# A retention layer in float32: one weight split between the two halves of the rotation, and one between the late tiles of x

## The reference, cut to the layer that the change touches

The model has two blocks of two layers each; the second layer of the first block mixes with retention. `h` has 528 rows (16 meta tokens and 512), of which the first 16 are not needed behind this layer.

## Time and profile before

| what | value |
|---|---|
| median of 3 runs | 3146.03 us |
| the profiled execution's own time | 3142.84 us |
| its span | 3141.0 us |
| PE busy | 2915.9 us (93%) |
| DVE busy | 1404.7 us (45%) |
| ACT busy | 921.8 us (29%) |
| POOL busy | 608.2 us (19%) |
| share of PE in the chain that ended last | 84% |
| share of DVE in that chain | 6% |
| granted TensorE clock, mean | 0.963 |

### The profile page before, as it was taken

One profiled execution on the slowest core, in us unless ns is written; L12 is line 12 of the kernel. 1 busy time (PEld: TensorE's weight loads), 2 busy tenths in 40 slices (PEclk: granted clock), 3 DMA queues, 4 the chain that ended last, 5 costly groups with the idle time before them and its releaser, 6 DMA issues.

```text
span 3141.0 us, 42538 instructions
## 1 busy us (share of the span) xinstructions
PE 2915.9 (93%) x17578; PEld 2259.1 (72%) x17578; DVE 1404.7 (45%) x2488; ACT 921.8 (29%) x1715; POOL 608.2 (19%) x532
## 2 busy tenths in 40 slices
PE   8999999999999999999999898888699997998885
PEld 7659999998888778888787555555577775555553
DVE  5634323343454543233444453323588844533334
ACT  4543313232223333132322121111335821211112
POOL 1404101120111121012100352222000002522220
PEclk9999999999999999999999899999899998999998
DMA  4012232221222222322235899999622138999996
GB/s 141 27 55 68 95 95 81 95 91 63 79 81 71 68 73 92 104 94 94 81 98 214 323 414 415 417 416 415 252 81 74 54 112 353 413 414 417 416 416 270
DMA packets 239097, 599.25 MB, mean 191 GB/s; under 512 B 32617, under 2 KB 177508, under 8 KB 189742
## 3 DMA queue, kind: packets, MB, share of 16 engines
q1 hardware_dynamic: 214500, 568.43, 47.5%
q0 software_dynamic: 23904, 27.90, 2.7%
q10 hardware_dynamic: 490, 0.08, 0.0%
HBM read 606.69 MB, written 39.89 MB: 206 GB/s over the span
## 4 chain that ended last, share of the span: by engine, by line
PE 84%; DVE 6%; DMA 4%; issue 3%; ACT 2%; SPq 1%; POOL 1%; ACTq 0%; DVEq 0%; POOLq 0%
PE ps L101 79%; PE ps L104 5%; DMA sb_arena<-in_exp_w_dram 2%; DVE sb_tmpA L118 1%; DMA sb_wx<-in_exp_w_dram 1%; DVE sb_arena L126 1%; DVE sb_arena L118 1%; DVE sb_ws L118 1%; SPq L144 1%; POOL sb_arena L118 0%; DVE sb_tmpA L129 0%; ACT sb_arena L112 0%; DMA sb_arena<-x_rows,sb_smallu 0%; DMA sb_arena<-y_rows 0%; ACT sb_hs L108 0%
## 5 line engine op out<-in xcount | busy, mean ns | idle before, releaser
L101 PE MATMUL ps<-sb_hs,sb_ws 128*128 128x264 f32 (+1 forms) x6384 | 1106.4, 335 | 17.1 <-ACT sb_hs L108 7.5
L101 PEld LDWEIGHTS ps<-sb_hs,sb_ws 128*128 128x128 f32 x6384 | 971.3, 190 | 147.6 <-issue 16.5
L118 DVE TENSOR_TENSOR sb_ws<-sb_ring,sb_ws 128x1024 fp32r<-128x1024 f32 x279 | 370.6, 1333 | 425.6 <-ACT sb_ws L112 425.2
L112 ACT CAST sb_ws<-sb_ring 128x1024 fp32r<-128x1024 f32 x279 | 290.8, 1046 | 333.7 <-PE ps L101 318.1
L101 PE MATMUL ps<-sb_arena 128*64 128x256 f32 (+18 forms) x1652 | 355.6, 431 | 32.4 <-issue 25.6
L101 PE MATMUL ps<-sb_br,sb_ws 128*128 128x264 f32 (+1 forms) x2304 | 367.4, 321 | 0.0
L101 PEld LDWEIGHTS ps<-sb_br,sb_ws 128*128 128x128 f32 x2304 | 332.4, 188 | 34.2 <-issue 0.5
L101 PEld LDWEIGHTS ps<-sb_arena 128*64 128x64 f32 (+6 forms) x1652 | 203.4, 163 | 136.4 <-issue 74.9
L101 PE MATMUL ps<-sb_ring,sb_arena 128*64 128x256 f32 (+2 forms) x1506 | 275.9, 443 | 21.7 <-issue 19.0
L108 ACT ACTIVATE sb_arena<-ps 64x256 f32<-64x256 f32 (+6 forms) x192 | 76.1, 407 | 743.3 <-PE ps L101 718.9
L118 DVE TENSOR_TENSOR sb_arena<-sb_arena,ps 64x256 f32<-64x256 f32 (+1 forms) x160 | 66.4, 423 | 490.8 <-ACT sb_arena L108 441.4
(11 more groups left out here) (199 smaller groups left out, 2596.2 us busy)
## 6 DMA issues: line engine op xcount, KB each, us to landing
sb_ring<-in_exp_w_dram SPq DMA_DIRECT2D x113, 1024.0 KB
sb_hx<-in_exp_w_dram SPq DMA_DIRECT2D x92, 1024.0 KB
sb_arena<-in_exp_w_dram SPq DMA_DIRECT2D x66, 1024.0 KB
sb_wx<-in_exp_w_dram SPq DMA_DIRECT2D x66, 1024.0 KB
sb_ring<-in_mlp_w_dram SPq DMA_DIRECT2D x64, 1024.0 KB
sb_hT<-in_exp_w_dram SPq DMA_DIRECT2D x47, 1024.0 KB
sb_ring<-in_od_w_in_dram SPq DMA_DIRECT2D x24, 1024.0 KB
sb_ring<-in_conv_w_in_dram SPq DMA_DIRECT2D x12, 1024.0 KB
```

Source lines behind the costliest of these rows:

```text
L101: return self.e.matmul(o, l, r, start=start, stop=stop, skip_group_check=True)
L112: return self.e.copy(o, i)
L118: return self.e.tensor_tensor(o, a, b, op)
```

```diff
-        def two_first_splits(e, split, m):
+        def two_first_splits(e, split, m, done=0):
-            for _ in range((3, 1, 1, 1, 3, 1, 3, 1)[m]):
+            for _ in range((3 - done, 1, 1, 1, 3, 1, 3, 1)[m]):
                 split(e)
...
             ret_scaled_act(e, 3)
             split_hi(e)
-            late_hi(range(12, 16))
+            late_hi(range(12, 13))
+            split_hi(e)
+            late_hi(range(13, 16))
             for m in range(8):
-                two_first_splits(e, split_hi, m)
+                two_first_splits(e, split_hi, m, 1)
                 square_act(e, ("out", 1), m, 2)
...
                     e.wait_ge(*pool_rot["x2", h, z])
                     e.tt(x2, x2, t0, ALU.add).then_inc(*dve_rot.mark(("rope", h, z)))
+                    if z == 0:
+                        split_lo(e)
                 for n, m in enumerate(tiles(vg_cols(h))):
-                    if n > 0:
+                    if n > 1:
                         split_lo(e)
...
             ret_scaled_dve(e, 3)
-            late_lo(range(12, 16))
+            late_lo(range(12, 13))
+            split_lo(e)
+            late_lo(range(13, 16))
             for m in range(8):
-                two_first_splits(e, split_lo, m)
+                two_first_splits(e, split_lo, m, 1)
                 sum_dve(e, ("out", 1), m, ALPHA, 2)
```

## The result

Over 14 runs of each kernel the time went from a median of 3147.95 us to 3139.43 us (3133.02 to 3144.93). The ratio is 0.9975 with a 95% interval of 0.9967 to 0.9983. On 3147.95 us this is 7.9 us less, between 5.4 and 10.4 us (the two medians differ by 8.5 us). The interval reaches to both sides of the bound of 0.2%: that the kernel is faster is clear, that it is faster by more than 0.2% is only likely.

A forecast was written before the change was run, and what follows sets the result against it. The prediction took TensorE to bound the kernel, waiting now and then for VectorE's splits. Removing waits gave 4.3 us in heads 1 to 3 plus 1.4 us in the output layer: 3146.0 less 5.7 is 3140.3 us, range 3134.5 to 3146.0.

The forecast's parts named there:

- three heads and the output layer: Heads 1 to 3 of the retention and the output layer's start: gains of 4.3 us and 1.4 us, sum 5.7 us.
- nothing in head 0: Retention, head 0: no old head's output to scale, so no gain.
- The five waits of 5.9 us: TensorE over four heads and the output layer's start: waited 5 times for a split, longest 1.4 us.
- 1.44 us a head: Retention, heads 1 to 3: TensorE's wait for the late split goes in each, 4.3 us in all.
- 1.39 us in the output layer: Output layer's start: TensorE idled behind four lower parts of late x and the split; moving the split gives 1.4 us.
- the split moved into the rotation: Between the rotation's halves in heads 1 to 3: split of 1.2 us ends near 808.4, TensorE wants it at 812.6.
- the later work come 1.2 us later without harm: VectorE in heads 1 to 3: rotation's rest and next split delayed, next tile wanted only after one more of nearly 6 us.
- The way to a slower kernel: VectorE waits mid rotation for ScalarE's cast: 4 x 1.2 us lost, output layer 1.2 us more, 3152 us; chance of slower 0.04.
- the sum of 0.18%: Whole kernel: 4.3 + 1.4 = 5.7 us, all on TensorE's path.
- the order on VectorE: Heads 1 to 3: VectorE finished both rotation halves and a copy before splitting at 812.76 a part cast at 801.49.

## Why the prediction was right, and where a term was too small

**The main cause.** The kernel is faster because TensorE no longer waits for VectorE's lower weight part at four places: once in each of heads 1 to 3 of the retention and once at the start of the output layer. With the split in the rotation moved alone, the time from head 0's transposes on TensorE to head 3's was 268.4 us where it was 273.4; with the output layer's split moved alone, the time from there to VectorE's first sum of the output layer was 49.5 us where it was 51.2. Together that is 6.7 us, inside the measured 7.9 us (5.4 to 10.4).

**Where the gain is.** The prediction put it at three heads and the output layer, with nothing in head 0, and a forecast of 3140.3 us (3134.5 to 3146.0); 3139.4 us was measured. Each place is confirmed: heads 1 to 3 went from 91.1 to 89.5 us each, head 0 kept its 57.8 us, and with either part put back its wait of 1.4 us came back while the other's stayed away. That the forecast is only 0.9 us off is partly luck: the gain was 2.2 us larger than the sum, but the kernel before also came out 1.9 us slower over 14 runs (3147.95 us) than the 3146.03 us that the forecast started from. The five waits of 5.9 us that the prediction named as what the change acts on include one of 0.16 us in front of head 0, which the change leaves alone and the sum rightly did not price.

**The size of each wait.** The prediction took 1.44 us a head and 1.39 us in the output layer, the idle time in the matmul rows, and summed to 5.7 us. Measured were 1.68 us (5.03 / 3) and 1.70 us. This is the term that was too small. The idle time of a matmul row is less than what the wait costs, as two rows of head 1 in the kernel before show, the last matmul ahead of the wait and the first behind it:

```profile
812.30 0.28 PE L101 MATMUL ps<-sb_hs,sb_ws 128*128 128x264 f32 x1
814.02 0.39 PE L101 MATMUL ps<-sb_hs,sb_ws 128*128 128x264 f32 x1 [1.44 <-DVE sb_ws L118]
```

Without a wait these matmuls start 0.12 to 0.13 us apart (192 of them took 24.08 us), though each is recorded as 0.28 us, so their rows overlap. Here the starts are 1.72 us apart, 1.60 us more than usual and not 1.44, and the first matmul behind the wait is 0.10 us longer than the others. That makes 1.70 us, against the 1.68 us that a head gained; the same sum in the output layer (starts 1.78 us apart where 0.23 is usual, and 0.10 us more) makes 1.65 us, against 1.70. The rows of the weight loads come nearer by themselves: in the kernel before they had been idle for 1.65 us in head 1 and 1.82 us in the output layer.

```profile
814.02 27.93 PEld L101 LDWEIGHTS ps<-sb_hs,sb_ws 128*128 128x128 f32 x144 [1.65 <-DVE sb_ws L118]
...
1070.00 10.05 PEld L101 LDWEIGHTS ps<-sb_ys,sb_ws 128*128 128x128 f32 x44 [1.82 <-DVE sb_ws L118]
```

The longer first matmul may come from its weights, which after a wait are loaded at its own start (814.02 in both rows) and not beside the matmul ahead; no run separates this. In the kernel after, the first load of the output layer's fifth part stands at 1064.63, 0.22 us ahead of its matmul. The Trainium skill, "TensorE: Matmul & The Clock Gate", section "Step-by-step: what each phase is for", says that TensorE can draw weight loads ahead of matmuls still under way; these rows agree. The granted clock was 1.00, the upper of its two levels (2.4 GHz), in this stretch in both kernels, so it is no part of this.

**The margins.** The prediction had the split moved into the rotation end over 4 us before it was needed and the later work come 1.2 us later without harm. It ended 4.4 us ahead (at 809.71 us, against 814.07 us when TensorE turned to it), and the second half of the rotation came 0.95 us later. A useless VectorE operation of 1.07 us added between the two halves of the rotation cost the heads 2.4 us in the kernel before and nothing in the changed one. The margin in the output layer is far thinner: there the split ended 0.08 us before TensorE loaded its weights.

**The way to a slower kernel.** The fear was that VectorE would wait in mid rotation for ScalarE's cast and hand over the following parts late. It did not wait: in head 1 the cast ended at 803.99 us and the first half of the rotation at 808.58 us. In the output layer the inserted split took 2.3 us, where the same operation takes 1.2 us with GpSimd idle, since GpSimd was busy beside it. The prediction had not priced this, and it used up nearly all of the margin. The last lower part of x then ended 1.1 us later after head 3's transposes than before (45.25 against 44.12 us), and TensorE, that reaches it only in the second half of its weight part, did not wait.

**The chances.** "Within 0.2%" had 0.58 and "faster" 0.38, from the sum of 0.18%. The measured 0.25%, with an interval of 0.17% to 0.33%, lies just past the bound. What the four waits cost beyond their idle time at the matmuls is 1.0 us of the difference (6.7 less 5.7); the remaining 1.2 us of the measured 7.9 are within its interval, and no trace gives them a place.

**Why one profiled pair shows 2.0 us.** All seven kernels that were traced do the same work behind the output layer's first sum, and it took between 2062.5 and 2071.2 us; the work up to head 0's transposes, where they differ only in head 0's VectorE work (which cost no time there), took between 751.0 and 755.5 us. This scatter is larger than the change, and the pair of profiled executions had 1.5 us of it against the changed kernel ahead of the stretch and 3.3 us behind it, which leaves 2.0 us of the 6.7. The 6.7 us of the stretch and the ratio over 14 runs are the measures to go by.

## What to carry to other kernels

When the engine that sets the time waits now and then for a small preparation by a helper engine, look whether that preparation's input was ready long before and the helper was only busy with something not yet wanted; the order on the helper can be changed without adding an operation, and the margin (when it is done against when it is wanted) tells both the gain and how much more may stand in front of it. Take what a wait costs from the starts on either side of it, less their usual distance, with what the first matmul behind it is longer, and not from the idle time of the matmul row, which was 0.24 to 0.31 us too small here. Look also at what else runs beside the moved operation at its new place: it may take longer there, as the split in the output layer did with 2.3 us and not 1.2. For a change of 0.2%, compare stretches of the trace that repeat to 0.1 us, beside the times of many runs.

## What the runs showed of the hardware that was not expected

Without GpSimd's work beside it, VectorE would not have been late in heads 1 to 3. A split of a weight part, 128x1024 with both inputs in SBUF, took 2.32 us while GpSimd multiplied two SBUF tiles of 128x512, and 1.22 us when that product was cut to one column; four scalings took 4.7 us against 2.5. GpSimd paid as well: its four products took 7.31 us, 1.67 to 2.28 us each, where 26 GpSimd operations of the same shape on other SBUF tiles, with VectorE idle beside them, take 1.04 us each (12 more, which read `sb_hT`, take 1.3). With that product cut to one column in heads 0 to 2 the wait in the heads went away altogether, 273.4 to 268.4 us, with no split moved. VectorE came to the split 4.4 us earlier, and all of it is in these durations: it had no pause between the scalings, the splits and the rotation in either kernel. The prediction put the late split down to the order on VectorE, which is half of it: the order made the split late only because the work ahead of it had been stretched by those 4.4 us, and either remedy alone takes the whole wait away.

The Trainium skill, "SBUF — State Buffer", section "SBUF: two separate sides", says that a VectorE operation with two SBUF inputs and a GpSimd operation that reads SBUF exclude each other: whichever starts first holds the port pair for its whole instruction. This case's durations agree: both engines' operations lengthened together, by about the other's time. The split grew by 1.10 us, where the GpSimd operation alone takes 1.04 us; the product beside the split grew by 1.24 us, where a split alone takes 1.22 us; the other three grew by 0.63 to 0.70 us, where a scaling alone takes 0.69 us.
